# Gate coefficients spread across partitions through device memory instead of by TensorE transposes

**Trace summary.** How to read it: one execution, slowest core, us unless ns; L and a number is a source line. 1 busy time by engine, 2 the same in 40 slices (tenths; PEclk the granted TensorE clock), 3 DMA queues, 4 the chain that set the end, 5 groups by cost and what they waited for, 6 DMA issues and landing times.

```text
span 532.8 us, 8593 instructions
## 1 busy us (share of the span) xinstructions
PE 522.4 (98%) x3095; PEld 396.5 (74%) x3095; DVE 380.2 (71%) x620; ACT 309.4 (58%) x625; POOL 47.1 (9%) x89
## 2 busy tenths in 40 slices
PE   8999999999999999999999999999999999999995
PEld 7777867778777777777887687678777777677784
DVE  3696996679877686856747589668987768678432
ACT  5757735724867676673534782654476656667433
POOL 4101100131000000000520110012100000000000
PEclk9999999999999999999999999999999999999998
DMA  9777475275222223321333845635513232211014
GB/s 268 203 220 194 98 174 113 61 153 135 80 79 61 58 54 70 80 59 41 94 96 90 210 124 148 121 98 121 122 60 117 67 93 47 59 35 36 6 42 118
DMA packets 102427, 54.65 MB, mean 103 GB/s; under 512 B 42081, under 2 KB 100593, under 8 KB 102385
## 3 DMA queue, kind: packets, MB, share of 16 engines
q1 hardware_dynamic: 99232, 49.63, 37.0%
q0 software_dynamic: 1536, 3.15, 2.4%
q10 hardware_dynamic: 1616, 1.32, 0.8%
HBM read 44.12 MB, written 2.10 MB: 87 GB/s over the span
## 4 chain that ended last, share of the span: by engine, by line
PE 91%; DVE 3%; issue 2%; DMA 2%; ACT 1%; POOL 0%; SPq 0%; POOLq 0%; DVEq 0%; ACTq 0%
PE z_ps L1636 14%; PE z_ps L1638 14%; PE z_ps L1637 14%; PE o_ps L1774 5%; PE t_ps L1739 5%; PE o_ps L1636 4%; PE o_ps L1638 4%; PE o_ps L1637 4%; PE a_ps L1774 3%; PE s_ps L1716 3%; PE z_ps L1716 3%; PE t_ps L1749 2%; PE s_ps L1855 1%; PE t_ps L1843 1%; PE t_ps L1744 1%
## 5 line engine op out<-in xcount | busy, mean ns | idle before, releaser
L1636 PE MATMUL z_ps<-h_hi,w_hi 128*128 128x512 f32 x248 | 101.5, 409 | 0.9 <-DVE E L1286 0.9
L1638 PE MATMUL z_ps<-h_hi,w_lo 128*128 128x512 f32 x248 | 97.0, 391 | 0.0
L1637 PE MATMUL z_ps<-h_lo,w_hi 128*128 128x512 f32 x248 | 96.8, 390 | 0.0
L986 ACT ACTIVATE w_hi<-stage 128x1024 fp32r<-128x1024 f32 x54 | 57.1, 1058 | 53.8 <-PE z_ps L1638 29.2
L1237 DVE TENSOR_TENSOR w_lo<-stage,w_hi 128x1024 fp32r<-128x1024 f32 x54 | 65.9, 1221 | 8.4 <-ACT w_hi L986 7.7
L1173 ACT ACTIVATE probsT<-t_ps 128x512 f32<-128x512 f32 (+1 forms) x70 | 41.7, 595 | 42.3 <-PE t_ps L1739 32.8
L1636 PEld LDWEIGHTS z_ps<-h_hi,w_hi 128*128 128x128 f32 x248 | 46.6, 188 | 15.2 <-issue 4.7
L1638 PEld LDWEIGHTS z_ps<-h_hi,w_lo 128*128 128x128 f32 x248 | 46.5, 188 | 10.4
L1637 PEld LDWEIGHTS z_ps<-h_lo,w_hi 128*128 128x128 f32 x248 | 46.7, 188 | 8.3 <-issue 0.2
L1524 DVE TENSOR_REDUCE mn<-s_ps 128x1 f32<-128x384 f32 (+3 forms) x44 | 26.2, 638 | 27.8 <-PE s_ps L1724 27.7
L1164 ACT ACTIVATE probs<-s_ps,mn 128x128 f32<-128x128 f32 (+3 forms) x64 | 33.1, 526 | 16.3 <-DVE mn L1524 16.1
(11 more groups left out here) (267 smaller groups left out, 1053.9 us busy)
## 6 DMA issues: line engine op xcount, KB each, us to landing
stage<-in_w_in SPq DMA_DIRECT2D x27, 512.0 KB, 4.0
stage<-in_w_in SPq DMA_DIRECT2D x34, 256.0 KB, 3.9
probsT<-swp SPq DMA_DIRECT2D x72, 64.0 KB, 2.1
stage<-in_cmp_k_w SPq DMA_DIRECT2D x8, 512.0 KB, 4.3
stage<-in_cmp_v_w SPq DMA_DIRECT2D x8, 512.0 KB, 4.7
stage<-in_w_out SPq DMA_DIRECT2D x8, 512.0 KB, 3.4
stage<-in_w_out SPq DMA_DIRECT2D x16, 256.0 KB, 3.8
swp<-E POOLq DMA_DIRECT2D x48, 64.0 KB, 2.3
```

The costliest lines, as they stand in the source:

```text
L986: act.activation(split_into(n)[0], stage_of(key), ACT.Copy).then_inc(hi_split, 1)
L1636: pe.matmul(bank, w_hi[:, slot, at:at + P], x_hi, start=first, stop=False)
L1637: pe.matmul(bank, w_hi[:, slot, at:at + P], x_lo, start=False, stop=False)
L1638: ins = pe.matmul(bank, w_lo[:, slot, at:at + P], x_hi, start=False, stop=last)
```

**Old kernel.**

| what | value |
|---|---|
| median of 3 runs (lowest to highest) | 535.4 us (534.45 to 535.41) |
| the profiled execution: its own time, its span | 534.57 us, 532.8 us |
| mean granted clock of TensorE in it, of full speed | 0.997 |
| TensorE (PE) busy | 522.4 us, 98% of the span |
| VectorE (DVE) busy | 380.2 us, 71% |
| ScalarE (ACT) busy | 309.4 us, 58% |
| GpSimd (POOL) busy | 47.1 us, 9% |
| chain that ended last, by engine | PE 91%, DVE 3%, issue 2%, DMA 2%, ACT 1% |

**Task.**

```python
z = h @ w_in
y_lru = rg_lru(causal_depthwise_conv(u_lru, conv_w, conv_b), wa, ba, wi, bi, lam)
o_cmp, p_cmp = cmp_attention(q, compress(kc, ...), compress(vc, ...))
o_slc = slc_attention(q_rot, apply_rope(ks), vs, idx, ok)   # softmax(q k) v
o_win = win_attention(q_rot, apply_rope(kwn), vwn)          # softmax(q k) v
gates = jax.nn.sigmoid(gate_logits).reshape(B, S, N_HEADS, 3)
y_nsa = gates[..., 0:1] * o_cmp + gates[..., 1:2] * o_slc + gates[..., 2:3] * o_win
y = concat([y_lru * silu(g_lru), y_nsa * silu(g_nsa)])
return x + y @ w_out
```

**Change tried.** "K" now ends with a transposition of 32 x 32 blocks on VectorE: `coef` has 32 columns (8 used, the rest zero), and `coef_t[b]` holds, in each group of 32 partitions, heads on partitions and 32 queries along the row. GpSimd's queue writes that to a device memory tensor `coef_rows[b]`, waits until it has landed, and reads it back with two transfers, one per group of heads, each repeating its four rows over 64 partitions of `spread_c[b]`. The transposes by TensorE, the evictions by ScalarE and the wide copies by VectorE go. In the schedule, both coefficient sets of query block 0 are made in set 1, both of block 1 in set 3, and the others in sets 5, 7, 9 and 11; every "O" of a set comes after its first turn.

```diff
--- before.py
+++ after.py
@@ -53,7 +53,7 @@
 
 N_START = KT
 PIECES = ((8, 8) + (4,) * 8 + (2, 0), (8, 8, 8) + (4,) * 9)
-COEFS_AT = ((), ((0, 0),), ((0, 1),), ((1, 0),), ((1, 1),), (), ((2, 0),), (), ((2, 1),), (), ((3, 0),), ((3, 1),), ())
+COEFS_AT = {1: ((0, 0), (0, 1)), 3: ((1, 0), (1, 1)), 5: ((2, 0),), 7: ((2, 1),), 9: ((3, 0),), 11: ((3, 1),)}
 GATED_AT = {6: 0, 8: 1, 10: 2}
 X_ON_ACT, N_WARM, N_IDLE = (1, 2, 4, 6), 10, 6
 HALF = KT * P // 2
@@ -196,16 +196,6 @@
     for n, tiles in enumerate(SETS, 1):
         before = PIECES[l][n - 1]
         turns = [("T", key) for key in tiles if key not in FAR]
-        coefs = [("T", ("B", *group)) for group in COEFS_AT[n]]
-        if n == len(SETS) - 1:
-            owed, coefs = coefs, []
-        if n == len(SETS):
-            turns += owed
-        if n in (1, 2):
-            turns += coefs
-            coefs = []
-            if n == 2:
-                turns[2:] = [turns[-1], *turns[2:-1]]
         gaps = max(1, len(turns) - 1)
         share = [before * (gaps - at) // gaps - before * (gaps - at - 1) // gaps for at in range(gaps)] + [0]
         for at, turn in enumerate(turns):
@@ -213,18 +203,20 @@
             if at == 0:
                 if late:
                     add(late)
-                add(*(("O", *group) for group in ended(n - 1) if group not in COEFS_AT[n]))
-                add(*(("K", *group) for group in COEFS_AT[n]))
+                add(*(("O", *group) for group in ended(n - 1)))
+                if n == 1:
+                    add(*(("K", *group) for group in COEFS_AT[n]))
             if at == 1:
                 add(*tanhs)
                 if n < len(SETS) and SETS[n][0] in FAR:
                     add(("D", SETS[n][0]))
+                if n > 1:
+                    add(*(("K", *group) for group in COEFS_AT.get(n, ())))
                 add(*silus)
                 tanhs, silus = [], []
                 if n in GATED_AT:
                     add(("Y", GATED_AT[n]), ("YH", "n", GATED_AT[n]))
             fill(share[at])
-        add(*(("O", *group) for group in ended(n - 1) if group in COEFS_AT[n]))
         split("HI")
         lows, splits = splits, 0
         if n in GATED_AT:
@@ -234,7 +226,7 @@
             a, b = steps.pop(0), steps.pop(0)
             add(("S", a), ("MX", a, 0), ("MX", a, 1))
             close()
-            add(("S", b), ("MX", b, 0), ("MX", b, 1), exps(a, 0), exps(a, 1), *coefs, exps(b, 0))
+            add(("S", b), ("MX", b, 0), ("MX", b, 1), exps(a, 0), exps(a, 1), exps(b, 0))
             late = exps(b, 1)
         else:
             close()
@@ -450,7 +442,7 @@
             self.turn_bank.append(place[0] if place else 0)
             earlier = [n for n, bank in enumerate(self.turn_bank[:-1]) if bank == self.turn_bank[-1]]
             self.bank_turns.append(earlier[-1] if earlier else -1)
-        self.near_no = {key: n for n, key in enumerate(key for key in self.turns if key[1] != "B")}
+        self.near_no = dict(self.turn_no)
         self.far = [(st[1], *st[2]) for st in sched if st[0] == "D"]
         self.far_no = {key: n for n, key in enumerate(self.far)}
         self.weighed = [(st[1], *st[2]) for st in sched if st[0] == "W"]
@@ -525,7 +517,7 @@
         stage = sb("stage", [P, N_STAGE, KT * P])
         w_hi, w_lo = sb("w_hi", [P, N_RING, KT * P], F32R), sb("w_lo", [P, N_RING, KT * P], F32R)
         probs = sb("probs", [P, 8, SEQ])
-        probsT = sb("probsT", [P, N_SLOT + 2, SEQ])
+        probsT = sb("probsT", [P, N_SLOT + 1, SEQ])
 
         q_st = sb("q_st", [P, 8, SEQ], F32R)
         k_st = sb("k_st", [P, 2, 2, SEQ], F32R)
@@ -548,7 +540,7 @@
         kc_bd, vc_sb = sb("kc_bd", [P, N_KV * NC]), sb("vc_sb", [P, N_KV, HD])
         mask_c, row_ok = sb("mask_c", [P, TT, NC]), sb("row_ok", [P, TT])
         gates = sb("gates", [P, TT, N_GATE])
-        mn, rs, coef = sb("mn", [P, 2, N_KV, 4]), sb("rs", [P, 2, 2, 8]), sb("coef", [P, 8])
+        mn, rs, coef = sb("mn", [P, 2, N_KV, 4]), sb("rs", [P, 2, 2, 8]), sb("coef", [P, 32])
         mnc, rsc = sb("mnc", [P, TT, 8]), sb("rsc", [P, TT, 8])
         soft = sb("soft", [P, 5, 8])
         nsp, psp = sb("nsp", [P, 8]), sb("psp", [P, 8])
@@ -563,12 +555,12 @@
         fin_sq, fin_ms, fin_rt = sb("fin_sq", [P, TT, 2]), sb("fin_ms", [P, TT]), sb("fin_rt", [P, TT])
         x_tok = probs[:, :, :].rearrange("p (t a) n -> p t (a n)", t=TT)
         dump = [E[:, 2:4, :], E[:, 4:6, :], silu_g[:, 0:2, :], silu_g[:, 2:4, :]]
-        sq_tmp, sq_acc, spread_c = swp[:, 0, :], upad[:, CONV_W - 1:], [upad[:, CONV_W - 1:], probsT[:, N_SLOT + 1, :]]
+        sq_tmp, sq_acc, spread_c = swp[:, 0, :], upad[:, CONV_W - 1:], [upad[:, CONV_W - 1:], probsT[:, N_SLOT, :]]
+        coef_t, coef_rows = sb("coef_t", [P, 2, 32]), nc.dram_tensor("coef_rows", (2, 32, P), F32).ap()
         diag = probs[:, 0, :]
         UC, A = [probs[:, 0, :], probs[:, 1, :]], [probs[:, 2, :], probs[:, 3, :]]
         M, IU = [probs[:, 4, :], probs[:, 5, :]], [probs[:, 6, :], probs[:, 7, :]]
         THR, THI, TH, SQ = (probsT[:, n, :] for n in range(4))
-        wide_c = probsT[:, N_SLOT, :]
         yn_hi, yn_lo = q_st[:, 0:GROUP, :], q_st[:, GROUP:2 * GROUP, :]
 
         z_ps, s_ps, t_ps = psum("z_ps", 2), psum("s_ps", 2), psum("t_ps", 2)
@@ -607,7 +599,8 @@
         flat_ok, flat_act, hid_in, hid_tanh, hid_ok = sem("flat_ok"), sem("flat_act"), sem("hid_in"), sem("hid_tanh"), sem("hid_ok")
         rot_ok, rope_hi, rope_lo, swapped = sem("rot_ok"), sem("rope_hi"), sem("rope_lo"), [sem(f"swapped{k}") for k in range(N_SWP)]
         cs_sub, cs_exp, cs_ok = sem("cs_sub"), sem("cs_exp"), sem("cs_ok")
-        min_ok, exp_ok, coef_ok, spread_ok, o_done = sem("min_ok"), sem("exp_ok"), sem("coef_ok"), sem("spread_ok"), sem("o_done")
+        min_ok, exp_ok, coef_ok, o_done = sem("min_ok"), sem("exp_ok"), sem("coef_ok"), sem("o_done")
+        coef_out, spread_in = [sem(f"coef_out{k}") for k in range(2)], [sem(f"spread_in{k}") for k in range(2)]
         pt_act, pv_done = sem("pt_act"), sem("pv_done")
         blocks_ok, landed = sem("blocks_ok"), sem("landed")
         ynsa_ok, ynsa_hi, ynsa_lo = sem("ynsa_ok"), sem("ynsa_hi"), sem("ynsa_lo")
@@ -616,7 +609,7 @@
         fin_act, fin_dve = sem("fin_act"), sem("fin_dve")
 
         z_free, a_free = {"dve": z_dve, "out": x_new, "fin": fin_read}, {"dve": a_dve, "act": a_act}
-        N_CONST = 8
+        N_CONST = 9
 
         def wait_x(eng, m):
 
@@ -710,9 +703,7 @@
             old = plan.bank_turns[n]
             if plan.turn_bank[n]:
                 eng.wait_ge(exp_ok, plan.exps[per_layer(plan.steps, plan.turns[n][0] + 1) - (plan.turn_bank[n] < 3)])
-            if old >= 0 and plan.turns[old][1] == "B":
-                eng.wait_ge(spread_ok, plan.coef_no[(plan.turns[old][0], *plan.turns[old][2:])] + 1)
-            elif old >= 0:
+            if old >= 0:
                 wait_turned(eng, plan.turns[old])
 
         def scored(m, g):
@@ -921,6 +912,7 @@
                                base=-(CMP_LEN - 1), pattern=[[P, TT]], channel_multiplier=1).then_inc(consts, 1)
             pool.memset(kc_bd[:, :], 0.0).then_inc(consts, 1)
             pool.memset(mhalf[:, :], -0.5).then_inc(consts, 1)
+            pool.memset(coef[:, :], 0.0).then_inc(consts, 1)
             pool.memset(vc_sb[:, :, :], 0.0).then_inc(consts, 1)
             pool.memset(upad[:, 0:CONV_W - 1], 0.0).then_inc(consts, 1)
             pool.wait_ge(consts, N_CONST)
@@ -966,6 +958,23 @@
                     for a in range(4):
                         pool.dma_start(swp[32 * a:32 * a + 32, n % N_SWP, :],
                                        e_slot((l, name))[32 * (a ^ 1):32 * (a ^ 1) + 32, :]).then_inc(swapped[n % N_SWP], 16)
+                elif kind == "K":
+                    _, l, i, b = st
+                    n = plan.coef_no[(l, i, b)]
+                    pool.wait_ge(coef_ok, n + 1)
+                    if n >= 2:
+                        pool.wait_ge(spread_in[b], 32 * (n // 2))
+                    pool.dma_start(coef_rows[b].rearrange("h (a q) -> a h q", a=4), coef_t[:, b, :]).then_inc(coef_out[b], 16)
+                    if i >= 1:
+                        pool.wait_ge(o_done, group_no[(l, i - 1, b)] + 1)
+                    elif b == 0:
+                        pool.wait_ge(conv_ok, CT * (l + 1))
+                    elif l >= 1:
+                        pool.wait_ge(o_done, group_no[(l - 1, TT - 1, 1)] + 1)
+                    pool.wait_ge(coef_out[b], 16 * (n // 2 + 1))
+                    for g in range(N_KV):
+                        pool.dma_start(spread_c[b][g * HD:(g + 1) * HD, :].rearrange("p (r q) -> p r q", r=GROUP),
+                                       coef_rows[b][0:8, :].rearrange("(r g) q -> g r q", g=N_KV)[g].partition_broadcast(HD)).then_inc(spread_in[b], 16)
                 elif kind == "FMEAN":
                     t = st[2]
                     pool.wait_ge(fin_mean, t + 1)
@@ -1167,19 +1176,9 @@
```

(39 more changed lines are left out.)

**Outcome.** Change in run time: -0.79%.

The changed kernel takes 530.91 us (530.39 to 531.80) against 535.07 us for the old one on the same chip: a ratio of 0.9921, 95% interval 0.9908 to 0.9934. It is faster by some 4 us; the profiled execution took 530.39 us, with a span of 528.5 us and a granted clock of 0.998.

The account below looks back on a forecast made before the run. TensorE was taken as the limit, busy for 98% of the span. From 535.4 us, 8.0 us of removed transposes less a 1 us charge for the new path gave a forecast of 528.5 us, range 525 to 535.

Parts of the forecast that it names:

- TensorE sets the end: TensorE is busy for 98% of the span and holds 91% of the chain of waits, so removed work counts almost fully.
- The gain: On TensorE, sixteen groups of four transposes go: ten at 0.58 us and six at 0.36 us, 8.0 us together.
- the charge of 1 us for the new path: VectorE through GpSimd's queue to the products: small delays absorbed by idle time, so 1 us charged for both layers.
- The path's length: Query block 0, both branches: write, wait, two reads, then the second pair, 8.4 us; coefficients ready near 148.5 spread by 157.
- The feared doubling of the path: New transfers cut into pieces of 128 and 512 bytes might double the path from 8.4 to 16.8 us.
- VectorE's 2.75 us of idle time: Idle on VectorE before 163.49, claimed to absorb a small delay of its products in query block 0.
- The "two sets" between coefficient and use: Later query blocks have two sets between making a coefficient and using it, taken as room for the new path.
- The way to the other side: Path doubled to 16.8 us, VectorE stands until about 165.5, reductions some 6 us late per layer: 539 us; slower 0.14.

**Why the prediction was right, and which terms were off.**

The prediction said that TensorE sets the end, that sixteen groups of transposes taken from its stream are worth 8.0 us, that the new path through device memory costs 1 us net, and that the time would be 528.5 us, in a range of 525 to 535. Measured were 530.91 us, with a ratio of 0.9921 (0.9908 to 0.9934): faster, as forecast, and inside the range, but by 4.2 us and not by the 6.9 us that 528.5 stood for.

**The main cause.** TensorE lost sixteen groups of four transposes, and that is worth about 8 us. With the transposes gone and no transfers in their place (the products then multiply by another tile), the kernel took 526.71 us against 534.58, 7.9 us less. About half of that is lost again because VectorE, which works in order, stands at coefficients that have not landed: three of its products (weighted sum times spread coefficients) waited 4.43, 4.58 and 6.86 us for their transfer. With all transfers kept and no product waiting for them, the kernel took 526.54 us, the same as without transfers within the spread of the runs. So waiting is what costs, and not the traffic of the transfers.

**The gain was sized well, if a little low.** It was read from the distance between starts in the timeline (0.58 us for a group between scores and weighted sum, 0.36 us inside the stream of projections), and not from the records, which overlap and read 0.66 and 0.60 us. Stretches that held one group of the first kind became 0.58 to 0.60 us shorter. Stretches that held one of the second kind became 0.44 to 0.47 us shorter, so 0.36 us was some 0.1 us short: in the old trace the matmul behind such a group, at 158.41, also held the stream for 0.31 us, and the next one for 0.24.

```profile
158.72 0.39 PE L1637 MATMUL z_ps<-h_lo,w_hi 128*128 128x512 f32 x1
158.96 0.39 PE L1638 MATMUL z_ps<-h_hi,w_lo 128*128 128x512 f32 x1
```

By these distances the sixteen groups are worth 10 x 0.59 + 6 x 0.45 = 8.6 us, where the prediction had 8.0.

**The step that was off is the charge of 1 us for the new path.** By the distances between fixed points of TensorE's timeline (the first scores of each set) the loss was 3.9 us: 1.7 in layer 0 and 0.7 in layer 1 behind the second product of query block 0, and 1.5 at the end of layer 0. Three things went into it.

- *The path's length.* The estimate was 8.4 us for two coefficient sets in a row; the trace shows 12.97 us, from 148.87 to 161.84. It had used one landing of 2.3 us for each transfer, taken from existing transfers; the two writes on this path took 3.1 and 2.8 us to land and the last two reads 4.0 to 4.1. In the trace 0.29 us passed before the first issue; from the start of the write's issue to the start of the reads it was 3.70 us; the issues of these two reads took 1.24 us; the second write took 3.07 us to the start of its reads, and from there to the product it was 4.67 us. The feared doubling of the path did not happen, but half of the way to it did.
- *What stands behind the wait.* The estimate credited VectorE's 2.75 us of idle time. With 8.4 us the coefficients would have landed at 157, when VectorE had not yet come to the product (157.4); with 12.97 us it stood 4.43 us. The change also moves the second product from the end of its set to the start, ahead of 1.09 us of block transposition and 0.65 us of gate product, which used to run first. With that product alone moved back to the end of the set, and still waiting, the complete kernel took 527.74 us (ratio 0.9877, 0.9857 to 0.9898), and the distance between the scores of sets 2 and 3 in layer 0 fell from 9.80 to 8.15 us, where the old kernel has 8.12. In layer 1 the same distance fell from 11.56 to 10.89 us, the old kernel's. With that product waiting for nothing it took 527.99 us, no better.
- *The "two sets" between coefficient and use.* For the later blocks the prediction took two sets as room enough. At the end of layer 0 the last two sets hold only 2 and 0 pieces of projections: the last coefficients are ready at 233.55, and the old kernel multiplied by them at 240.85. The new path was through at 240.41, on a stream that had come earlier, and TensorE idled 2.12 us instead of 0.55. With this product alone waiting for nothing the kernel took 529.16 us beside 530.50 for the changed one, and the idle time was 0.49 us. In layer 1, where these sets hold 4 pieces each, the same product did not wait for its transfer.

**The way to the other side** had a doubled path of 16.8 us, because of many small pieces, and a time of 539 us. The issue on GpSimd took 0.73 us for a write of 128 rows and 0.62 us for a read of 256, against 0.50 us for the older transfers of 32 rows; the pieces hardly showed there. The Trainium skill's page "DMA: Bandwidth & Descriptors" (section "Anatomy of one DMA — SWDGE (gpsimd) path") says that one can emit a lot of descriptors before their cost shows; the 0.62 to 0.73 us agree. The fit in that section of the Trainium skill, 2.0 us plus bytes over 436 thousand per us, would give an estimate of 2.04 us for the write of 16 KB and 2.3 us for a read of 128 KB; the trace shows landings of 2.4 us and of 3.2 to 3.4 us, so here the fit is short by about a us for the reads that repeat rows over partitions. What of these reads makes them land late (the pieces, the repetition, the source) no run separates.

What stays open: 8.6 us of gain less 3.9 us of losses is 4.7 us, and the two spans differ by 4.3 us. Two stretches outside the losses came out longer. The start of the attention stage in layer 0 came 0.37 us later after the change, but over the eight traces of this case it lies anywhere between 130.53 and 131.98 us. From the scores of set 5 to those of set 6 in layer 0 it took 7.90 us where the old kernel had 7.64, and still 7.86 us with no product waiting and no transfers, so neither makes it; its cause is open. No complete kernel was made that mends both places.

**What to carry to other kernels.**

Work taken off the limiting engine is priced by the distance between starts. Here that price held to 0.02 us for a group before the weighted sum; for a group inside the projections it was 0.1 us short, because the matmul behind the group was slower too and was not counted in. What replaces it must be laid against the time until its consumer on every occurrence, the shortest one above all: here eleven of sixteen products did not wait at all, and three of the others cost half the gain. On an engine that works in order, put a wait for a slow path behind the work that does not need it; moving one product behind two instructions won back about half of what the waits had cost.

**What the runs showed of the hardware that was not expected.**

From issue to landing, a read of four short rows repeated over 64 partitions (128 KB) took 3.3 us at the median; the write of 16 KB to device memory took 2.4 us, no more than the older moves of 64 KB inside the core's own memory (2.4 us in the same run). The line of the reads (min/median/max us):

```profile
DMA to landing us min/median/max: 2.9/3.3/4.8
```

The added traffic did not slow the rest by more than the runs can tell: GpSimd's queue moved 7.63 MB instead of 3.15 MB, and the kernel with these transfers and the one without them took 526.54 and 526.71 us.
